# The samples' down projection in a streaming encoder layer: activations stationary in four column groups instead of weights stationary

### What does this kernel compute?

```python
h = rms_norm(x, pre_mix_w); p = h @ w_in              # mixer: retention heads and a short convolution
x = x + rms_norm(concat([ret, cnv]) @ w_out, post_mix_w)
h2 = rms_norm(x, pre_ffn_w)                           # (L, 1024)
u = causal_dwconv(h2 @ w_up, cache_ffn, ffn_conv_w)   # (L, 4096), 3 taps
f = (gelu(u) * (h2 @ w_gate)) @ w_down                # (L, 4096) @ (4096, 1024)
x = x + rms_norm(f, post_ffn_w)
# prompt: 8 streams, L = 4096; sample: 8 streams, L = 16
```

### Which lines change?

The sample's down projection is turned round: `act_s` is stationary, 16 columns at a time, and `w_down` moves, 512 columns at a time. Four matmuls are issued after one another to four column groups of the array (`tile_position=(0, 32 * g)`), whose results lie in partitions 0, 32, 64 and 96 of PXf: groups 0 and 1 sum the even and odd 128-channel blocks for output columns 0 to 511, groups 2 and 3 for 512 to 1023. These are 64 matmuls in place of 256. The result has the rows in partitions, so the copy `fT_s` and the 8 transposes go.

The two partial sums of each half are added, and the row group is closed, inside tile 3: ScalarE copies three of the four sums to SBUF in unit 1 (into `down_s` and `down_2`, which lie over state tiles of phase 1), VectorE adds in unit 2, ScalarE squares in unit 3, VectorE makes the mean in unit 4, GpSimd the power in unit 5, VectorE scales and adds the residual in unit 6, and SyncE stores in unit 10. `y_norm` is split in `y_mean` and `y_close`, with the same instructions for all other row groups.

```diff
+    down_s = S2.rearrange("p a h e -> p (a h e)")
+    down_2 = S_bf.rearrange("p a h e -> p (a h e)").bitcast(F32)
-    fT_s = hb_f[:, 784:912].rearrange("p (c j) -> p c j", c=8)
...
 # TensorE
                 if t == FT:
                     e.wait_ge(s_sdv, SD["m3"])
-                    for dd in range(8):
-                        for c in range(32):
-                            x = e.matmul(PXf[:, dd * DEC:(dd + 1) * DEC], lhsT=wdv(dd // 4, c)[:, (dd % 4) * 128:(dd % 4 + 1) * 128], rhs=act_s[:, c, :], start=(c == 0), stop=(c == 31))
-                    x.then_inc(s_spe, 1)
-                    e.wait_ge(s_sact, SA["fT"])
-                    for dd in range(8):
-                        x = e.transpose(out=PXf[:DEC, dd * 128:(dd + 1) * 128], in_=fT_s[:, dd, :], identity=ident_f)
-                    x.then_inc(s_spe, 1)
+                    for c in range(0, 32, 2):
+                        for g in range(4):
+                            half, odd = divmod(g, 2)
+                            x = e.matmul(PXf[32 * g:32 * g + DEC, half * 512:(half + 1) * 512], lhsT=act_s[:, c + odd, :], rhs=wdv(half, c + odd),
+                                         start=(c == 0), stop=(c == 30), tile_position=(0, 32 * g))
+                            if c == 30:
+                                x.then_inc(s_spe, 1)
...
 # VectorE, in the units of phase 2
                     closing(closing2, t, c, t + 1)
+                    if t == FT + 1 and c == 2:
+                        e.wait_ge(s_sact, SA["fT"])
+                        e.tensor_tensor(out=down_s[:DEC, 0:512], in0=PXf[:DEC, 0:512], in1=down_s[:DEC, 0:512], op=ALU.add)
+                        e.tensor_tensor(out=down_s[:DEC, 512:1024], in0=down_2[:DEC, :], in1=down_s[:DEC, 512:1024], op=ALU.add).then_inc(s_sdv, 1)
+                    if t == FT + 1 and c == 4:
+                        y_mean(4 * FT + 4, DEC)
+                    if t == FT + 1 and c == 6:
+                        y_close(down_s, DEC, 4 * FT + 4)
...
-                if t == FT:
-                    u = 4 * t + 4
-                    y_norm(t, 4, PXf, DEC, u)
...
 # ScalarE, in the units
+                    if t == FT + 1 and c == 1:
+                        e.wait_ge(s_spe, SE["dn3"])
+                        e.wait_ge(d_out, 32)
+                        e.activation(out=down_s[:DEC, 0:512], in_=PXf[32:32 + DEC, 0:512], func=AF.Copy)
+                        e.activation(out=down_2[:DEC, :], in_=PXf[64:64 + DEC, 512:1024], func=AF.Copy)
+                        e.activation(out=down_s[:DEC, 512:1024], in_=PXf[96:96 + DEC, 512:1024], func=AF.Copy).then_inc(s_sact, 1)
+                    if t == FT + 1 and c == 3:
+                        e.wait_ge(s_sdv, SD["dn"])
+                        y_square(4 * FT + 4, DEC, down_s)
                     closing(closing2, t, c, t + 1)
...
-                if t == FT:
-                    e.wait_ge(s_spe, SE["dn"])
-                    e.activation(out=fT_s, in_=PXf[:, 0:8 * DEC].rearrange("p (d j) -> p d j", d=8), func=AF.Copy).then_inc(s_sact, 1)
-                    e.wait_ge(s_spe, SE["ft"])
-                    y_square(4 * t + 4, DEC, PXf)
...
 # GpSimd
+                    if t == FT + 1 and c == 5:
+                        ypow(4 * FT + 4, DEC)
...
 # SyncE
+                    if t == FT + 1 and c == 10:
+                        store_y(FT, 4)
...
-                if t == FT:
-                    store_y(t, 4)
```

More of the change, by code:

```diff
@@ L372, in build_program @@
         ID = count("ident idf te mask")
-        SD = count("rk rq gs pm S ah rb z c1 c2 c3 c4 c5 mix " + " ".join("h%d p%d a%d q%d r%d b%d o%d m%d" % ((g,) * 8) for g in range(4)))
+        SD = count("rk rq gs pm S ah rb z c1 c2 c3 c4 c5 mix " + " ".join("h%d p%d a%d q%d r%d b%d o%d m%d" % ((g,) * 8) for g in range(4)) + " dn")
         SA = count("v th tr rs hc rt u0 g0 u1 g1 u2 g2 u3 g3 fT fc")
         SO = count("rk kte rq rp")
-        SE = count("k v q g tr sc kv o E rt f w0 w1 w2 w3 dn ft co")
+        SE = count("k v q g tr sc kv o E rt f w0 w1 w2 w3 dn0 dn1 dn2 dn3 co")
         def freed(t, n):
@@ L921, in _, with y_mean, y_close @@
                             sin_args(k, 5, 28, 5)
-            def y_norm(t, s, pair, m, u):
+            def y_mean(u, m):
                 e.wait_ge(s_ysq, u + 1)
                 e.tensor_scalar(out=st_y[:m, u % 2, 1:2], in0=st_y[:m, u % 2, 0:1], scalar1=1.0 / D, scalar2=EPS, op0=ALU.mult, op1=ALU.add).then_inc(s_yaa, 1)
+            def y_close(pair, m, u):
                 e.wait_ge(s_ypw, u + 1)
@@ L983, in _ @@
                     u = y_unit(t, s)
-                    y_norm(t, s, PAIR[(36 * t + 32 + s) % 3], 128, u)
-                if t == FT:
-                    u = 4 * t + 4
-                    y_norm(t, 4, PXf, DEC, u)
+                    y_mean(u, 128)
+                    y_close(PAIR[(36 * t + 32 + s) % 3], 128, u)
         @block.scalar
@@ L1366, in _ @@
                     closing(closing2, t, c, t + 1)
+                    if t == FT + 1 and c == 5:
+                        ypow(4 * FT + 4, DEC)
                 if t + 1 < NT:
                     halo_in(32 * (t + 1))
-                for s in range(5 if t == FT else 4):
-                    u = y_unit(t, s)
-                    ypow(u, DEC if s == 4 else 128)
+                for s in range(4):
+                    ypow(y_unit(t, s), 128)
         @block.sync
```

### What does the profiler show before the change?

How to read it: one execution, slowest core, us unless ns; L and a number is a source line. 1 busy time by engine, 2 the same in 40 slices (tenths; PEclk the granted TensorE clock), 3 DMA queues, 4 the chain that set the end, 5 groups by cost and what they waited for, 6 DMA issues and landing times.

```text
span 1978.2 us, 34283 instructions; the slowest of 8 cores (1969.8 to 1978.2 us)
## 1 busy us (share of the span) xinstructions
PE 1926.7 (97%) x10334; PEld 908.6 (46%) x10334; DVE 1094.2 (55%) x2034; ACT 826.9 (42%) x1669; POOL 444.0 (22%) x877
## 2 busy tenths in 40 slices
PE   6899999999999999999999999999999999999998
PEld 3444554444454444444444544444444444444443
DVE  7664665755654752772575267347527726733542
ACT  4553544544544541551353056236315504622530
POOL 3343433433431210220121022012102202200100
PEclk9999999999999999999999999999999999999999
DMA  9766676786798961781565168348528716833421
GB/s 171 166 143 143 95 164 134 134 180 147 134 154 277 320 179 65 252 239 67 172 211 151 66 189 245 111 136 254 154 93 245 227 64 190 231 124 113 154 75 66
DMA packets 148309, 318.28 MB, mean 161 GB/s; under 512 B 72648, under 2 KB 74512, under 8 KB 148128
## 3 DMA queue, kind: packets, MB, share of 16 engines
q1 hardware_dynamic: 138752, 282.54, 47.6%
q0 software_dynamic: 9376, 33.56, 12.1%
HBM read 281.64 MB, written 77.34 MB: 181 GB/s over the span
## 4 chain that ended last, share of the span: by engine, by line
PE 89%; DMA 4%; DVE 2%; ACT 2%; issue 2%; POOL 0%; DVEq 0%; ACTq 0%; SPq 0%; POOLq 0%
PE RR L616 15%; PE GA L616 15%; PE GB L616 14%; PE GB L631 11%; PE RR L631 6%; PE GA L631 6%; PE GB L564 4%; PE GA L564 4%; PE GA L569 4%; PE GB L569 4%; DMA f_d<-po 3%; PE GA L582 1%; PE GB L582 1%; DMA xa<-xp 1%; PE PX L416 1%
## 5 line engine op out<-in xcount | busy, mean ns | idle before, releaser
L970 DVE SCALAR_TENSOR_TENSOR yc<-tmp,cvec,yc 128x512 f32<-128x512 f32 x256 | 192.3, 751 | 261.0 <-ACT yc L1204 260.9
L616 PE MATMUL RR<-hT,slab 128*128 128x512 bf16 x1408 | 320.0, 379 | 2.0 <-ACT po L1018 2.0
L616 PE MATMUL GA<-hT,slab 128*128 128x512 bf16 x1408 | 321.5, 380 | 0.0
L616 PE MATMUL GB<-hT,slab 128*128 128x512 bf16 x1280 | 290.9, 379 | 0.0
L1351 POOL COPY tmp<-halo_f 128x2 f32<-128x2 f32 x256 | 124.0, 485 | 465.1 <-DVE yc L974 465.1
L616 PEld LDWEIGHTS RR<-hT,slab 128*128 128x128 bf16 x1408 | 136.0, 98 | 163.2 <-issue 2.5
L616 PEld LDWEIGHTS GA<-hT,slab 128*128 128x128 bf16 x1408 | 136.5, 98 | 162.0 <-issue 2.1
L925 DVE TENSOR_SCALAR st_y<-st_y 128x1 f32<-128x1 f32 (+1 forms) x33 | 5.1, 154 | 340.9 <-ACT junk L1187 340.9
L616 PEld LDWEIGHTS GB<-hT,slab 128*128 128x128 bf16 x1280 | 123.6, 98 | 146.4
L974 DVE SCALAR_TENSOR_TENSOR yc<-tmp,cvec,yc 128x512 f32<-128x512 f32 x256 | 190.0, 742 | 0.8
L1173 ACT ACTIVATE qrot<-yc 128x512 bf16<-128x512 f32 x256 | 161.1, 629 | 17.0 <-DVE yc L974 16.9
(11 more groups left out here) (361 smaller groups left out, 3014.5 us busy)
## 6 DMA issues: line engine op xcount, KB each, us to landing
slab<-wug_d SPq DMA_DIRECT2D x256, 512.0 KB, 4.3
f_d<-po SPq DMA_DIRECT2D x32, 512.0 KB, 5.5
wug_d<-w_ug POOLq DMA_DIRECT2D x32, 512.0 KB, 6.6
xr<-xp SPq DMA_DIRECT2D x32, 512.0 KB, 6.9
x_d<-xr SPq DMA_DIRECT2D x32, 512.0 KB, 6.7
xr<-x_d SPq DMA_DIRECT2D x32, 512.0 KB, 4.1
yp<-xr SPq DMA_DIRECT2D x32, 512.0 KB, 2.6
xa<-xp SPq DMA_DIRECT2D x30, 512.0 KB, 5.7
```

The source lines that it names most:

```text
L616: x = e.matmul(pair[:, u * 512:(u + 1) * 512], lhsT=wugv[:, q % NWUG, u, k, :], rhs=hT[:, t % 2, :, k, :], start=(k == 0), stop=(k == 7))
L970: e.scalar_tensor_tensor(out=a, in0=up[:, 1:513], scalar=fwc(c, 1), in1=a, op0=ALU.mult, op1=ALU.add).then_inc(s_a1, 1)
```

### What were the times without the change?

| | us |
|---|---|
| runs (3) | 1977.38, 1978.43, 2301.87 |
| median | 1978.43 |
| the profiled execution, its own time | 1979.76 |
| its span, slowest core (6) | 1978.2 |
| spans of the eight cores | 1969.8 to 1978.2 |
| TensorE busy | 1926.7 (97%) |
| VectorE busy | 1094.2 (55%) |
| ScalarE busy | 826.9 (42%) |
| GpSimd busy | 444.0 (22%) |

### What was expected?

The prediction took TensorE's stream to bound the kernel: -10.38 us removed, +3.73 for the new block, +0.1 waiting, in sum -6.55 us, from the median 1978.43 to 1971.9 us. Range: 1969.0 to 1978.6 us.

### What happened to the run time?

Change in run time: -0.29%.

The changed kernel takes **1972.19 us** (median of 11 runs), the one before 1978.43 us; the ratio is 0.9971 with a 95% interval of 0.9962 to 0.9981, that is 3.8 to 7.5 us less. Runs in which the cores of one die are disturbed and take some per cent longer, as both kernels had, are not in the ratios and mean spans given here. The forecast was 1971.9 us. A second measurement on another chip, beside experiments 7 and 8, gave 0.9963 (0.9950 to 0.9976).

The account below looks back on a forecast made before the run.

Parts of the forecast that it names:

- The 10.38 us to be had: Sample's down projection, end of tile 2: its cost in TensorE's stream, 10.38 us of the 13.83 to unit 1, all removed.
- Four at a time: New block of 64 matmuls: four run at once, 16 rounds of 0.216 us, 3.73 us with switches and staggered starts.
- The 0.08 for three groups that start one issue step after each other: New block: about 0.08 us added because three column groups start one issue step after each other.
- Rivals 1 and 2: New block: 1, matmuls run one at a time, 1982.1 us, 10%; 2, two at a time, 1975.2 us, 13%.
- rival 1: New block: matmuls run one at a time, 14.0 us in place of 10.38, total 1982.1 us; chance 10%.
- The clock: New block and unit 0 of tile 3: clock stays at full, so the 1.51 us unit 0 lost come back.
- The closing in the next tile: Closing work moved into tile 3's units: hidden in the engines' slack except at unit 6, costing TensorE 0.1 us.
- a wait of 0 to 0.3 us before unit 9: Tile 3: TensorE waits for VectorE's late product of unit 6, 0 to 0.3 us, taken as 0.1.
- the 1.9 to 2.0: VectorE, tile 3: scaling and addition in unit 6 make unit 7's first operation and unit 6's product 1.9 to 2.0 us late.
- the slack of 1.95 us: Tile 3: time from the end of unit 6's product on VectorE to TensorE's start of the waiting unit, 1.95 us.
- Rival 3: Tile 3: intrusions in units 1, 2, 3 and 6 each cost TensorE 0.50 us, 2.0 in all, total 1973.8 us; chance 8%.
- The sum: Whole kernel: -10.38 + 3.73 + 0.1 = -6.55 us, from the median of 1978.43 to 1971.9 us.

Follow-up runs that it names:

- experiments 7 and 8: 7: changed kernel plus column groups for the mixer's sample matmuls and scaling in unit 7, ratio 0.9934; 8: changed kernel again, 0.9963; both to the kernel before.
- experiment 4: Kernel before, its 256 small matmuls split in two halves, ahead of and behind the prompt's row group 3: 1976.55 and 1978.23 us.
- experiment 3: Changed kernel with the block of 64 matmuls made three times over: 1978.41 us in one run.
- experiment 6: Kernel before with its 256 matmuls kept, transposes behind unit 1 of tile 3 and the closing over units 3 to 10: 1977.42 us in one run.
- experiment 12: Changed kernel with the scaling and addition of the sample's closing in unit 7 in place of unit 6: 1970.93 us in one run.
- experiment 5: Changed kernel with the closing put back between tiles 2 and 3 in each engine's queue, column groups kept: 1972.90 us in one run.
- experiment 8: Changed kernel unaltered, measured again on another chip: median 1971.46 us, ratio 0.9963 to the kernel before.
- experiment 1: Changed kernel with all 16 matmuls of a column group issued before the next group's: ratio 1.0004 to the kernel before.
- experiment 9: Changed kernel with all 64 matmuls in one column group, no partial sums to add: 1981.61 us, ratio 1.0018 to the kernel before.

### Why was the prediction right, and where it wasn't?

**The 10.38 us to be had.** Held: 13.83 us to unit 1 became 7.12, which is 6.71 less, against 6.65 forecast for block and unit (10.38 - 3.73). With experiment 4 the parts can be separated: 6.69 us of small matmuls became 3.65 with the switch (3.04), the round trip (0.52), the transposes at full clock (0.87), and the lower clock (2.30), which makes 6.73.

**Four at a time.** Held: 3.65 us from the end of the down projection to unit 0, against 3.73. That is 0.09 for going in, 16 rounds of 0.216, and 0.10 for going back. The 0.08 for three groups that start one issue step after each other did not show: in the rows the four start within 0.01 us. The bounds on either side were run: one at a time 13.92, two 7.01. Rivals 1 and 2 are refuted by the changed kernel's own trace. The sentence of the Trainium skill behind rival 1, that loads overlap with running matmuls only where the row group differs (TensorE: Matmul & The Clock Gate, Part 3), doesn't hold in these runs: all four groups use all rows, and all loads but the first are hidden in rounds of 0.216 us. The Trainium skill's 2.38 for three column tiles (TensorE: Matmul & The Clock Gate, Measured speedup vs the span model) gave, as an estimate, 4.4 us for the block; it took 3.56, and 13.92 / 3.56 is 3.9 for four groups.

**The clock.** The forecast held (1.00 in block and unit 0), and experiment 3 shows that it wasn't luck of a short block. Its reading of the kernel before was too simple: "when the array had run the small matmuls for 5 us" is what core 6 showed. The same working on all eight cores of that execution (mean granted clocks of 0.75 to 0.94 over the 6.7 us) puts the fall at 3.4 to 5.9 us. In experiment 6 the clock was down on core 0 after some 3.2 us of them (6.72 x 0.26 / 0.5 = 3.5 us before the end), and in experiment 4 it fell behind three halves of 3.4 us. And of the transposes' 1.66 us, 0.79 were the clock's too; the prediction booked them as work. The sum isn't touched, since all of it went.

**The closing in the next tile.** The copies ended as forecast, just ahead of the next unit. For unit 6 it said a wait of 0 to 0.3 us before unit 9 and took 0.1; it was 0.21, and experiment 12 shows the place. The delay was right: the product of unit 6 came 1.90 us later against unit 9's start than before (from 1.95 ahead to 0.05), as the 1.9 to 2.0 said, though the terms given add up to 1167.41 + 2.66 = 1170.07 and not 1169.95. What was put at nothing is the 0.26 us from the product's end to the matmul that waits for it (0.26 in experiment 5 too: 1142.72 + 0.69 = 1143.41, start at 1143.67). With it the slack of 1.95 us was 1.69, and 1.90 - 1.69 is the 0.21. Rival 3 (0.5 us at each of four intrusions) is refuted, as the starts show one wait. What the prediction didn't ask is what the move is worth: it costed it only as a risk. Experiment 5 gives 1.4 us, a fifth of the gain.

**The sum.** On TensorE's stream -6.71 + 0.21 = -6.50 us, forecast -6.55. The measured ratio gives -5.7 (-3.8 to -7.5), and the second measurement -7.3 (-4.7 to -9.9). The profiled executions differ by 7.3 us, 0.8 more than the stream explains. These 0.8 us lie ahead of the block: the slowest core of each, core 6 before and core 3 after, reaches the end of the prompt rows' down projection at 1129.83 and at 1129.06 us, a place that the eight cores of the kernel before reach between 1121.86 and 1129.83. The forecast read core 6 alone, whose way to unit 1 is 0.19 us over the mean. Over all cores the stream's change is -13.64 + 7.12 + 0.21 = -6.31 us, and the mean span of the eight cores in experiment 8 is 6.2 us below that of the kernel before on the same chip (1966.7 and 1972.9).

**Where the expectations failed.** In experiment 1 the theory that matmuls start strictly in the queue's order missed by 2.4 us of 13.8. In experiment 4 the theory that the clock stays up behind each half missed in 3 of 16 halves. In experiment 5 the wait expected at about 1 us was 1.58.

### What carries over to other kernels?

When few rows meet a wide weight, make the rows stationary and spread the product over the column groups; without the spreading it would have lost 3.6 us here. Price it by rounds of one moving pass, and issue the groups in turn or in runs of at most four. And when a result no longer needs TensorE to be finished, look at once at who stood still during the old round trip: the closing that had been free there would have cost 1.6 us (experiment 5) if it had not been spread over the next units, best at places where VectorE has nothing else (experiment 12).

### What did the runs show of the hardware that was not expected?

- It is as if a column group could hold four matmuls handed to it. Matmuls of another group, later in the queue, start beside the last four of a long run, so the start order is not the queue's order. Blocks of 64: 3.56 us for runs of one, 3.59 for runs of four, 7.93 for runs of eight, 11.35 for runs of sixteen. Four held per group fits all of these; that something is held there is inferred from the times.
- The clock stayed at the level of 2.4 GHz through 13.92 us of one group of 16 columns with 512 moving (experiment 9, granted 1.00) and through 10.47 us of four such groups, while behind 256 matmuls of full 128 x 128 stationaries with 16 columns moving it was at 1.2 GHz on all eight cores.
- When the clock fell varied between cores that run the same program: 3.4 to 5.9 us after the first small matmul in the kernel before (worked out above from the mean granted clocks), and behind only 3 of 16 bursts of 3.4 us. Unit 0 behind it paid 0.6 to 2.0 us.
